# Attention of a hybrid encoder block by pairs of heads: V stationary in 64-column halves, denominators from summed tiles

## The chip, the cores and the metric

The kernel runs on the 8 cores of one Trainium2 chip. Cores 0 to 3 sit on one die, cores 4 to 7 on the other. All cores run the same program on their own data and exchange nothing; each of the four sequences is shared by two cores, which take alternate blocks of 128 queries. The metric is device microseconds of the slowest core. Before the change two runs are shown, 2163.88 us and 2232.65 us, with a median of 2198.27 us.

## The reference

One pre-norm layer for x of 4 x 8192 x 1024. From the normalised and modulated input it projects q, k, v (8 heads of 64), forget logits, two gate paths, the input of a state-space layer (S5) and two merge gates. The part that the change touches is attention with a decaying bias:

```python
s = einsum('bqhd,bkhd->bhqk', qb, kb) * scale        # causal blocks of 128 queries
s = s + F[:, :, q0:kend, None] - F[:, :, None, :kend] # F = cumsum(log_sigmoid(f))
s = where(s_idx <= t_idx, s, neg)
p = softmax(s, axis=-1)
y = einsum('bhqk,bkhd->bqhd', p, vb)
```

Behind it y_a = y * silu(z_a); the S5 output goes through gelu, a sigmoid gate (w_glu) and silu(z_b); then merged = sigmoid(g_a) * (y_a @ w_up_a) + sigmoid(g_b) * (y_b @ w_up_b), and the result is rmsnorm(x + gate * (merged @ w_out)).

## The kernel before

Each core owns 4096 queries in 8 chunks of 512. The program has two stages with a barrier between them.

`front` normalises and projects all 8192 tokens of the sequence and stores K, Q, V, the S5 input and the normalised input to DRAM. F is folded into K and Q as extra rows, so a score tile is one product over 70 rows (`KR = 70`): 64 of the head, 6 for the bias. V is stored with a column of ones behind its 64 columns (65 in all).

`stage2` runs three kinds of work woven together. **Attention** goes in 1056 slots. A slot is two score tiles of 128 keys x 512 queries of one head: two products with 128 keys stationary and 512 queries moving (line 1488, tile `a_S`, 70 rows), one exponential over both, 128 x 1024, on ACT (line 1676, `a_pT`), then eight products with 128 x 128 of `a_pT` stationary and the 65 columns of V moving (line 1511, tile `a_O`). The ones column gives the softmax denominator in column 64, so DVE needs one reciprocal of 128 x 4 and one multiplication per head (`head`, lines 1693 and 1697). Diagonal tiles get a mask by a product of 128 columns (line 1492). When the 8 heads of a chunk are done, PE turns the result to channels-on-partitions by transposes (unit "T", line 1571), DVE writes it to `yaS`, and SP's queue stores it. **S5** runs in the first third of the slots: units S, W, Y of products with 256 moving columns. **Dense units** (za, zb, glu, ga, gb, ua, ub, o) are the gates and output projections of a finished chunk, 336 products of 128 x 128 by 512 columns per chunk and 2,688 in all. Each unit takes 4 or 8 products into one PSUM bank, and ACT or DVE evicts it.

The order is made by `plan()`. Every unit has a size in products and a cost per product (0.22 for a dense one), and each slot has a credit: `rate` gives 0.22 while S5 runs, 0.36 for dense units as long as attention lasts, and 0.95 behind it. A unit starts no earlier than the eviction of the unit two before it (`due`), since dense work has two banks (`z_pf`) during attention and all eight afterwards. PE runs its list in order: in step `a` the scores of slot a + 1, the outputs of slot a - 1, then the dense products that the plan put there. ACT runs the exponential of slot a, then evictions; DVE runs what the plan put at each slot, by slot and by a priority within it. The waits that matter: scores of slot a + 1 wait for the exponential of slot a - 1 (two buffers `a_S`); the exponential of slot a waits for the scores and for the outputs of slot a - 3 (three buffers `a_pT`); outputs wait for their exponential; a dense unit waits for the eviction of its bank. SP's queue loads K and V in chunks of 1024 keys, four buffers deep. What the plan could not place in the 1056 slots runs behind the last of them, the tail, where only dense work is left.

## Time and profile before

| | us |
|---|---|
| median of the runs shown | 2198.27 |
| lowest, highest run | 2163.88, 2232.65 |
| profiled execution, span of the slowest core (core 5) | 2211.0 |
| spans of all cores in it | 2147.0 to 2211.0 |
| PE busy | 2029.0 (92%), 17,458 products |
| ACT busy | 1525.6 (69%) |
| DVE busy | 1052.3 (48%) |
| POOL busy | 370.7 (17%) |
| DMA | 301.93 MB, mean 137 GB/s |

The profiled execution's own time is given by its span of 2211.0 us, 12.7 us above the median of the runs shown. The shares are means over stages with different limits. In the page's forty slices PE is at 80 to 90 per cent nearly everywhere, and ACT is at 80 per cent or more only from the twelfth to the thirty-second slice, which is attention; in the last seven slices it is at a third or less. So the span is read in three stretches, the front up to about 620 us, attention up to about 1793 us, and the tail.

### The profile page before, as it was taken

Reading aid. Unit: us, or ns where it says so; the run is one execution under the profiler, and the core shown is the slowest. Engines: PE = TensorE matmul, PEld = TensorE weight load, DVE = VectorE, ACT = ScalarE, POOL = GpSimd, SP = SyncE. Lnnn points to the kernel's source line nnn. Section 1 sums busy time; section 2 is a strip of 40 time slices with the busy share of each in tenths; the row PEclk is TensorE's granted clock in tenths of the full one; section 3 lists DMA queues with packets and bytes.
Section 4 is the critical chain, followed back from the end, with each engine's and each line's share of the span. In section 5 each row is a group of like instructions: output and inputs, shape, how many; then the busy total and the mean of one; then the engine's idle time right before and its main releaser. Section 6 shows DMA issues by size and latency. Waiting matters only on the chain.

```text
span 2211.0 us, 50519 instructions; the slowest of 8 cores (2147.0 to 2211.0 us)
## 1 busy us (share of the span) xinstructions
PE 2029.0 (92%) x17458; PEld 1088.8 (49%) x17458; DVE 1052.3 (48%) x1889; ACT 1525.6 (69%) x1977; POOL 370.7 (17%) x455
## 2 busy tenths in 40 slices
PE   5899998888889989899999899989999899999997
PEld 1455444443445555555555555555565454444442
DVE  5476777677646666563113211222123236446443
ACT  2455554566589999899999999998999853133231
POOL 2234334333123323221000100001000101011000
PEclk9899999999989999999999999999999899888887
DMA  9966696455758798655232424226232613031120
GB/s 245 205 177 183 181 279 196 116 181 158 205 159 212 194 208 211 186 157 150 69 94 75 124 72 134 77 78 180 76 92 81 188 59 93 22 115 56 60 76 39
DMA packets 157972, 301.93 MB, mean 137 GB/s; under 512 B 24744, under 2 KB 90696, under 8 KB 154504
## 3 DMA queue, kind: packets, MB, share of 16 engines
...
## 4 chain that ended last, share of the span: by engine, by line
PE 59%; ACT 6%; DMA 3%; issue 3%; DVE 1%; SPq 0%; POOL 0%; DVEq 0%; ACTq 0%; POOLq 0%
PE a_S L1488 20%; PE a_O L1511 9%; PE z_pf L1611 9%; PE a_S L1611 5%; ACT a_pT L1676 4%; PE z_pf L1597 3%; DMA a_V<-V_d 3%; PE z_pf L1582 3%; PE a_O L1611 2%; PE a_S L1597 2%; PE a_S L1582 2%; PE a_O L1597 1%; PE a_O L1582 1%; PE z_pf L1541 1%; PE a_S L1492 1%
## 5 line engine op out<-in xcount | busy, mean ns | idle before, releaser
L1676 ACT ACTIVATE a_pT<-a_S 128x1024 bf16<-128x1024 f32 x1056 | 1036.7, 1025 | 65.5 <-PE a_O L1511 22.3
L1488 PE MATMUL a_S<-a_Q,a_K 70*128 70x512 bf16 (+3 forms) x2304 | 648.5, 366 | 80.8 <-ACT a_pT L1676 41.3
L1511 PEld LDWEIGHTS a_O<-a_V,a_pT 128*128 128x128 bf16 x8448 | 398.0, 98 | 227.1 <-issue 16.1
L1511 PE MATMUL a_O<-a_V,a_pT 128*128 128x65 bf16 x8448 | 435.4, 194 | 0.2 <-ACT a_pT L1676 0.2
L1488 PEld LDWEIGHTS a_S<-a_Q,a_K 70*128 70x128 bf16 x2304 | 192.5, 98 | 289.8 <-issue 204.4
...
L659 PE MATMUL p_pf<-p_hT,wu 128*128 128x512 bf16 x512 | 127.6, 406 | 27.0 <-DVE p_Q L818 13.9
L1785 DVE SCALAR_TENSOR_TENSOR z_t<-z_th,z_pf 128x512 f32<-128x512 bf16 x70 | 48.1, 687 | 186.2 <-PE z_pf L1597 185.6
L482 POOL TENSOR_SCALAR p_hn<-p_x,p_rstd 128x1024 bf16<-128x1024 f32 x32 | 102.8, 3213 | 195.0 <-DVE p_rstd L834 194.6
L1693 DVE RECIPROCAL a_rec<-a_O 128x4 f32<-128x4 f32 x64 | 11.8, 185 | 244.5 <-PE a_O L1511 244.5
L633 PE MATMUL p_pf<-wv,p_hT 128*128 128x512 bf16 x512 | 123.6, 385 | 4.6 <-DVE p_V L817 2.4
L659 PE MATMUL p_pf<-p_hT,wk 128*128 128x512 bf16 x512 | 119.2, 385 | 0.0
L1611 PE MATMUL z_pf<-z_hT,z_wgb 128*128 128x512 bf16 x336 | 103.3, 401 | 0.0
L659 PEld LDWEIGHTS p_pf<-p_hT,wu 128*128 128x128 bf16 x512 | 51.6, 103 | 96.4 <-issue 49.0
L1582 PE MATMUL z_pf<-z_wo,z_mg 128*128 128x512 bf16 x272 | 82.6, 392 | 0.0
L686 ACT ACTIVATE p_V<-p_pf 128x512 bf16<-128x512 f32 x44 | 26.5, 604 | 81.4 <-PE p_pf L633 81.4
L1668 ACT ACTIVATE z_th<-a_S 128x512 bf16<-128x512 f32 x38 | 22.5, 597 | 82.2 <-PE a_S L1611 70.8
L659 PEld LDWEIGHTS p_pf<-p_hT,wk 128*128 128x128 bf16 x512 | 49.6, 99 | 53.6 <-issue 3.2
L633 PEld LDWEIGHTS p_pf<-wv,p_hT 128*128 128x128 bf16 x512 | 47.9, 99 | 55.3 <-issue 8.2
L1642 ACT ACTIVATE z_junk<-z_x 128x1024 bf16<-128x1024 f32 x32 | 33.7, 1053 | 59.3 <-DVE z_x L1798 59.2
L686 ACT ACTIVATE p_uT<-p_pf 128x512 bf16<-128x512 f32 (+1 forms) x44 | 25.6, 586 | 68.3 <-PE p_pf L659 67.9
L696 ACT ACTIVATE p_hn<-p_x 128x1024 bf16<-128x1024 f32 x64 | 67.5, 1057 | 3.9 <-DMA p_x<-x 3.9
...
## 6 DMA issues: line engine op xcount, KB each, us to landing
a_K<-K_d SPq DMA_DIRECT2D x288, 140.0 KB
a_V<-V_d SPq DMA_DIRECT2D x288, 130.0 KB
...
```

Of the source, the lines that this page charges most:

```text
L482: pool.tensor_scalar(out=hn[s % 2][:, t, :], in0=xt[:, t, :], scalar1=rstd[s % 2][:, t:t + 1], scalar2=None, op0=ALU.mult).then_inc(s_hnp, 1)
L633: mm = pe.matmul(p_t[:], lhsT=h_t[:, kc, fc * 128:(fc + 1) * 128], rhs=wv[:, kc, :], start=(kc == 0), stop=(kc == 7))
L659: mm = pe.matmul(p_t[:], lhsT=wt[:, kc, fc * 128:(fc + 1) * 128], rhs=h_t[:, kc, :], start=(kc == 0), stop=(kc == 7))
L686: return act.activation(out=dst, in_=src, func=AF.Copy, scale=scale)
L696: act.activation(out=hn[s % 2][:, t, :], in_=xt[:, t, :], func=AF.Square, accum_out=ss[s % 2][:, t:t + 1]).then_inc(s_sq, 1)
L1488: mm = pe.matmul(S[a % 2][:, c0:c0 + nq * 128], lhsT=k_t[:, k0:k0 + 128], rhs=q_t[:, i0 * 128:(i0 + nq) * 128], start=(j == 0), stop=(not ...
L1511: mm = pe.matmul(o3[:, i0 + t, :], lhsT=pT[a % 3][:, c0:c0 + 128], rhs=v_t[:, kt - 8 * c, :], start=new, stop=ends)
L1582: mm = pe.matmul(p, lhsT=merged[:, kc, t * 128:(t + 1) * 128], rhs=wo[:, kc, fh * 512:(fh + 1) * 512], start=(kc == 0), stop=(kc == 7))
L1597: mm = pe.matmul(p, lhsT=wt[:, kc, fc * 128:(fc + 1) * 128], rhs=y[:, kc, :], start=(kc == 0), stop=(kc == 3))
L1611: mm = pe.matmul(p, lhsT=wt[:, kc, fc * 128:(fc + 1) * 128], rhs=hTb[b % 2][:, kc, :], start=(kc == 0), stop=(kc == 7))
L1676: act.activation(out=pT[a % 3][:], in_=S[a % 2][:], func=AF.Exp).then_inc(s_exp, 1)
L1785: v.inc(dve.scalar_tensor_tensor(out=t_[:], in0=thb[2 * (fc % 2) + k][:], scalar=1.0, in1=banks[W.bank[name, b, fc]], op0=ALU.add, op1=ALU ...
```

## The change

The change makes a slot one tile of 128 keys for the two heads of a pair (w = 0 to 3), so the number of slots stays 1056 and an exponential still covers 128 x 1024.

- **Outputs.** V of one head, 128 keys x 64 columns, is stationary in one half of the array's columns and 512 columns of `a_pT` move; the other head goes to the other half. Two products (64 output partitions each) replace eight. The result lands with channels on partitions in one bank (`a_Y`, single), so the transposes go, and so does the ones column of V. DVE copies `a_Y` out once per unit (four units per chunk, `unit_out`), and the first outputs of a unit wait for that copy; the plan puts them one step later.
- **Denominators** are products of their own (`denominators`, tile `a_D`): ones in 16 of 64 stationary columns, again in two halves. They are taken of one slot's `a_pT` up to slot 300 (`DIRECT`), of the sum of two slots up to slot 480 (`BY_TWO`), of four slots behind it; the last three slots of a unit are a pair and a single. There are 296 singles, 150 pairs and 115 fours, 561 groups. The sums are additions of 128 x 1024 bf16 on DVE (`sums`, tile `a_sum`), 1 for a pair and 3 for four: 495.
- **Normalisation** per chunk: DVE copies `a_D`, inverts it in four pieces, splits it into two bf16 halves; PE spreads it over partitions with `sel` (unit "R", 4 of 2 products), DVE multiplies (`scaled`).
- **All products in halves.** With `SPLIT_S` and `SPLIT_F` every score, mask, S5 and dense product that the plan places before the end of attention is written as two products of 64 stationary columns, each with its own weight load, with the same moving columns (`mm`). In the tail they stay whole.
- **Plan.** The credit for dense units becomes 0.36, 0.47 and 0.52 for the three ranges of slots. Chunks are taken in the order 0, 7, 6, ..., 1. `a_pT` has five buffers, and the exponential of slot a also waits for the sum or denominator that reads slot a - 5.
- **Smaller.** The four strided copies per chunk (`natural`, line 1754) go, with the reordering in the access pattern of `zb` instead. K and V come in chunks of 512 keys of two heads, as many transfers as before (288 each). The store of a finished chunk moves from SP's queue to ACT's, as four transfers. The front writes V without ones.

```diff
+DIRECT = 300
+BY_TWO = 480
+RATE_1, RATE_2, RATE_4 = 0.36, 0.47, 0.52
+SPLIT_S = True
+SPLIT_F = True
...
+def den_groups(W):
+
+
+    W.groups, W.group_of = [], {}
+    ring = 0
+    prev = 0
+    for u in range(32):
+        o, f, e = u // 4, W.first[u], W.last[u]
+        full = list(range(f, e - 2))
+        sets = []
+        while full:
+            head = u % 4 == 0 and o >= 1 and full[0] < f + 6
+            n = 1 if full[0] < DIRECT and not head else 2 if full[0] < BY_TWO or head or len(full) < 4 else 4
+            sets.append(full[:n])
+            full = full[n:]
+        sets += [[e - 2, e - 1], [e]]
+        for ss in sets:
+            n, b = len(ss), ss[-1]
+            G = Ctx()
+            G.slots, G.id, G.chunk, G.w = ss, len(W.groups), o, u % 4
+            G.pieces = W.slots[b][2]
+            G.bufs = []
+            if n == 1:
+                at = b + (2 if b == f else 1)
+            else:
+                G.bufs = [(ring + i) % NSB for i in range(n // 2)]
+                ring += n // 2
+                at = b + (4 if n == 4 else 3)
+                if b == e - 1:
+                    at = b + 3
+            if u % 4 == 0 and o >= 1:
+                at = max(at, f + 5)
+            prev = at = max(at, prev)
+            G.at = at
+            for a in ss:
+                W.group_of[a] = G
+            W.groups.append(G)
+        W.den_end[u] = prev
+
...
-    size = {"S": (4, 0.11), "W": (4, 0.11), "Y": (7, 0.11), "T": (8, 0.06), "glu": (4, 0.22), "ua": (4, 0.22), "ub": (4, 0.22)}
+    size = {"S": (4, 0.11), "W": (4, 0.11), "Y": (7, 0.11), "R": (2, 0.22), "glu": (4, 0.22), "ua": (4, 0.22), "ub": (4, 0.22)}
     due = {}
+    turned = []
+    for G in W.groups:
+        n, b = len(G.slots), G.slots[-1]
+        if n >= 2:
+            dve.append((G.slots[1] + 1, 0, ("s", G.id, 0)))
+        if n == 4:
+            dve.append((b + 1, 0, ("s", G.id, 1)))
+            dve.append((b + 1, 0, ("s", G.id, 2)))
+    for u in range(32):
+        dve.append((W.last[u] + 1, 8, ("y", u)))
+    for o in range(NCH):
+        d = W.den_end[4 * o + 3] + 1
+        dve.append((d, 0, ("d", o)))
+        for i in range(4):
+            dve.append((d + i, 1, ("r", o, i)))
+        dve.append((d + 3, 1, ("hl", o)))
+        turned.append((d + 5, [("R", o, w) for w in range(4)]))
     def rate(s, kind):
-        return (0.22 if kind in ("S", "W", "Y") else 0.36) if s <= W.NSLOT else 0.95
+        if s > W.NSLOT or kind == "R":
+            return 0.95
+        if kind in ("S", "W", "Y"):
+            return 0.22
+        return RATE_1 if s < DIRECT else RATE_2 if s < BY_TWO else RATE_4
```

The products, the waits of PE and ACT, and DVE's new steps:

```diff
+            def mm(split, out, lhsT, rhs, start, stop):
+
+                if not split:
+                    return pe.matmul(out, lhsT=lhsT, rhs=rhs, start=start, stop=stop)
+                for k in (0, 64):
+                    m_ = pe.matmul(out[k:k + 64], lhsT=lhsT[:, k:k + 64], rhs=rhs, start=start, stop=stop)
+                return m_
+
...
+                for h in range(2):
                     for j, (kt, i0, nq, off, _) in enumerate(pieces):
+                        c0, k0 = h * 512 + off, (kt % 4) * 128
+                        k_t = Kc[chunk_at[o, w, kt // 4] % NKV]
+                        m_ = mm(SPLIT_S, S[a % 2][:, c0:c0 + nq * 128], k_t[:, h, k0:k0 + 128], Qb[u % 2][:, h, i0 * 128:(i0 + nq) * 128],
+                                j == 0, not masked and j == len(pieces) - 1)
...
+                if a == first[u] and u >= 1:
+                    pe.wait_ge(s_dve, dn["y", u - 1])
+                for j, (kt, i0, nq, off, _) in enumerate(pieces):
+                    v_t = Vc[chunk_at[o, w, kt // 4] % NKV]
+                    ends = a == last[u] and j == len(pieces) - 1
+                    for h in range(2):
+                        m_ = pe.matmul(Yp[h * 64:h * 64 + 64, i0 * 128:(i0 + nq) * 128], lhsT=v_t[:, kt % 4, h * 64:h * 64 + 64],
+                                       rhs=pT[a % NPT][:, h * 512 + off:h * 512 + off + nq * 128], start=(a == first[u]), stop=ends)
...
+            def denominators(G):
+                if G.id == 0 or W.groups[G.id - 1].chunk != G.chunk:
+                    pe.wait_ge(s_sel, 2)
+                    if G.chunk >= 1:
+                        pe.wait_ge(s_dve, dn["d", G.chunk - 1])
+                opens = G.id == 0 or W.groups[G.id - 1].chunk != G.chunk
+                closes = G.id == len(W.groups) - 1 or W.groups[G.id + 1].chunk != G.chunk
+                if len(G.slots) == 1:
+                    pe.wait_ge(s_exp, G.slots[0] + 1)
+                    src = pT[G.slots[0] % NPT]
+                else:
+                    pe.wait_ge(s_dve, dn["s", G.id, 0 if len(G.slots) == 2 else 2])
+                    src = sm[G.bufs[0]]
+                w1 = one_w[:, 48 - 16 * G.w:112 - 16 * G.w]
+                for j, (_, i0, nq, off, _) in enumerate(G.pieces):
+                    for h in range(2):
+                        m_ = pe.matmul(Dp[h * 64:h * 64 + 64, i0 * 128:(i0 + nq) * 128], lhsT=w1,
+                                       rhs=src[:, h * 512 + off:h * 512 + off + nq * 128], start=opens, stop=(closes and j == len(G.pieces) - 1))
+                m_.then_inc(s_den, 1)
```

```diff
-                if 1 <= a <= NSLOT:
-                    outputs(a - 1)
+                for s in (a - 2, a - 1):
+                    if 0 <= s < NSLOT:
+                        new = s in first[1:]
+                        if (s == a - 2 and new) or (s == a - 1 and not new):
+                            outputs(s)
+                for G in W.den_at[a]:
+                    denominators(G)
                 for _ in range(W.n_mm[a] if a < len(W.n_mm) else 0):
...
-                    if a >= 3:
-                        act.wait_ge(s_pv, 2 * (a - 2))
-                    act.activation(out=pT[a % 3][:], in_=S[a % 2][:], func=AF.Exp).then_inc(s_exp, 1)
+                    if a >= NPT:
+                        old = a - NPT
+                        G = W.group_of[old]
+                        act.wait_ge(s_pv, old + 1)
+                        if len(G.slots) == 1:
+                            act.wait_ge(s_den, G.id + 1)
+                        else:
+                            act.wait_ge(s_dve, dn["s", G.id, G.slots.index(old) // 2])
+                    act.activation(out=pT[a % NPT][:], in_=S[a % 2][:], func=AF.Exp).then_inc(s_exp, 1)
                 for key in W.act_at[a]:
                     step(key).then_inc(s_act, 1)
+                if a in W.store_at:
+                    o = W.store_at[a]
+                    act.wait_ge(s_dve, dn["R", o, 3])
+                    for w in range(4):
+                        act.dma_start(out=K.yaT_d[o, :, w, :], in_=yaS[o % 2][w]).then_inc(s_yst, 16)
...
+            def sums(gi, i):
+                G = W.groups[gi]
+                if i < 2:
+                    a0, a1 = G.slots[2 * i], G.slots[2 * i + 1]
+                    buf = G.bufs[i]
+                    dve.wait_ge(s_exp, a1 + 1)
+                    before = [H for H in W.groups[:gi] if buf in H.bufs]
+                    if before:
+                        dve.wait_ge(s_den, before[-1].id + 1)
+                        settled(0)
+                    v.inc(dve.tensor_tensor(out=sm[buf][:], in0=pT[a0 % NPT][:], in1=pT[a1 % NPT][:], op=ALU.add))
+                else:
+                    b0, b1 = G.bufs
+                    settled(0)
+                    v.inc(dve.tensor_tensor(out=sm[b0][:], in0=sm[b0][:], in1=sm[b1][:], op=ALU.add))
+
...
+                v.inc(dve.tensor_copy(out=Yn[o % 2][w], in_=Yp[:]))
+
+            def den_out(o):
+                dve.wait_ge(s_den, max(G.id for G in W.groups if G.chunk == o) + 1)
+                settled(0)
+                v.inc(dve.tensor_copy(out=den[:], in_=Dp[:]))
+
+            def invert(o, i):
+                settled(0)
+                cs = slice(i * 128, (i + 1) * 128)
+                v.inc(dve.reciprocal(out=den[:, cs], in_=den[:, cs]))
+
+            def halves(o):
...
+                v.inc(dve.tensor_copy(out=hi[:], in_=den[:]))
+                settled(0)
+                v.inc(dve.tensor_tensor(out=lo[:], in0=den[:], in1=hi[:], op=ALU.subtract))
...
+                v.inc(dve.tensor_tensor(out=yaS[o % 2][w], in0=Yn[o % 2][w], in1=banks[W.bank[key]], op=ALU.mult))
```

How it moves instructions: the first place is PE in the middle of attention, where a chunk's gates are being computed. Before (S0 and S1 are the score buffers, pT the exponentials, z_pf the dense banks):

```order
L1488 MATMUL a_S0<-a_Q2,a_K0 128x512 x2
L1511 MATMUL a_O1<-a_V0,a_pT0 128x65 x8
L1611 MATMUL z_pf0<-z_hT0,z_wga 128x512 x2
L1488 MATMUL a_S1<-a_Q2,a_K0 128x512
L1488 MATMUL a_S1<-a_Q2,a_K1 128x512
L1511 MATMUL a_O1<-a_V0,a_pT1 128x65 x8
L1611 MATMUL z_pf0<-z_hT0,z_wga 128x512
L1488 MATMUL a_S0<-a_Q2,a_K1 128x512 x2
L1511 MATMUL a_O1<-a_V0,a_pT2 128x65 x8
L1611 MATMUL z_pf0<-z_hT0,z_wga 128x512 x2
```

With the change, at a like place (a_Y the outputs, a_D the denominators):

```order
L1548 MATMUL a_S0<-a_Q0,a_K3 64x512 x4
L1584 MATMUL a_Y<-a_pT4,a_V3 64x512 x2
L1604 MATMUL a_D<-a_sum1,a_ones 64x512 x2
L1548 MATMUL z_pf0<-z_ybP,z_wgl 64x512 x2
L1548 MATMUL z_pf1<-z_hT0,z_wzb 64x512 x2
L1548 MATMUL a_S1<-a_Q0,a_K3 64x512 x4
L1584 MATMUL a_Y<-a_pT0,a_V3 64x512 x2
L1548 MATMUL z_pf1<-z_hT0,z_wzb 64x512 x6
L1548 MATMUL a_S0<-a_Q0,a_K0 64x512 x4
L1584 MATMUL a_Y<-a_pT1,a_V3 64x512 x2
L1548 MATMUL z_pf1<-z_hT0,z_wzb 64x512 x4
```

A slot's eight products of 65 columns became two of 512 in halves, a denominator comes in some slots, and each step holds two or three dense products (four or six halves) where it held one or two.

The second place is DVE, late in attention, where the up-projections (ua, ub: `z_t`, `z_mg`) are evicted. Before:

```order
L1785 SCALAR_TENSOR_TENSOR z_t0<-z_th0,z_pf0 128x512
L1785 SCALAR_TENSOR_TENSOR z_t1<-z_th1,z_pf1 128x512
L1791 TENSOR_TENSOR z_mg<-z_t0,z_t1 128x512
L1693 RECIPROCAL a_rec1<-a_O1 128x4
L1697 TENSOR_TENSOR a_yq1<-a_O1,a_rec1 128x4x64
L1785 SCALAR_TENSOR_TENSOR z_t2<-z_th2,z_pf0 128x512
L1785 SCALAR_TENSOR_TENSOR z_t3<-z_th3,z_pf1 128x512
L1791 TENSOR_TENSOR z_mg<-z_t2,z_t3 128x512
L1693 RECIPROCAL a_rec0<-a_O0 128x4
```

With the change:

```order
L1916 SCALAR_TENSOR_TENSOR z_t2<-z_th2,z_pf0 128x512
L1805 TENSOR_TENSOR a_sum1<-a_pT3,a_pT4 128x1024
L1916 SCALAR_TENSOR_TENSOR z_t3<-z_th3,z_pf1 128x512
L1922 TENSOR_TENSOR z_mg<-z_t2,z_t3 128x512
L1805 TENSOR_TENSOR a_sum2<-a_pT0,a_pT1 128x1024
L1809 TENSOR_TENSOR a_sum1<-a_sum1,a_sum2 128x1024
L1805 TENSOR_TENSOR a_sum0<-a_pT2,a_pT3 128x1024
L1805 TENSOR_TENSOR a_sum1<-a_pT4,a_pT0 128x1024
L1809 TENSOR_TENSOR a_sum0<-a_sum0,a_sum1 128x1024
L1805 TENSOR_TENSOR a_sum2<-a_pT1,a_pT2 128x1024
L1916 SCALAR_TENSOR_TENSOR z_t0<-z_th0,z_pf0 128x512
```

The sums of two and four slots stand between and ahead of the evictions that free the dense banks.

Counted over the whole order, 1,112 whole dense products stood in the 1056 slots before and 1,552 do now; behind the last slot 1,576 and 16 transposes stood before, and 1,136 and 8 of unit "R" do now. Up to the end of S5 (slot 359 before, 364 now) nearly no dense unit is placed in either.

## Rows read from the trace of the kernel before

**Rows 1.** spans in us and mean granted TensorE clock of two cores.

```profile
core 0: 2153.6 us, clock 0.975
...
core 5: 2211.0 us, clock 0.943
```

**Rows 2.** core 0 by stretch; busy us and count of each engine, clock, DMA.

```profile
core 0: us, PE busy (x) PEld busy (x) DVE busy (x) ACT busy (x) POOL busy (x), PEclk, DMA share, GB/s
625.00:1010.00 385.00, 350.97 (x4253) 214.15 (x4254) 243.25 (x380) 370.58 (x402) 106.88 (x166) 0.98 0.74 190
1010.00:1793.00 783.00, 748.11 (x8447) 443.87 (x8445) 189.46 (x320) 737.91 (x819) 36.91 (x56) 0.99 0.37 107
1793.00:2153.00 360.00, 342.88 (x1604) 155.18 (x1602) 204.79 (x286) 109.62 (x181) 32.94 (x54) 0.99 0.22 72
```

**Rows 3.** the last stretch of core 5, same columns.

```profile
1797.00:2211.00 414.00, 398.56 (x1584) 167.75 (x1581) 205.18 (x283) 109.11 (x179) 32.94 (x54) 0.83 0.19 63
```

**Rows 4.** timeline of PE, core 0, mid-attention: start us, us, line, tiles, count.

```profile
1401.29 0.60 PE L1488 MATMUL a_S<-a_Q,a_K 70*128 70x512 bf16 x2
1401.72 0.41 PE L1511 MATMUL a_O<-a_V,a_pT 128*128 128x65 bf16 x8
1401.96 0.60 PE L1611 MATMUL z_pf<-z_hT,z_wga 128*128 128x512 bf16 x2
1402.40 0.60 PE L1488 MATMUL a_S<-a_Q,a_K 70*128 70x512 bf16 x2
...
1407.17 0.22 PE L1492 MATMUL a_S<-msk,id_b 128*128 128x128 bf16 x1
1407.23 0.41 PE L1511 MATMUL a_O<-a_V,a_pT 128*128 128x65 bf16 x8
```

**Rows 5.** timeline of PE in the tail of core 0.

```profile
1903.88 3.62 PE L1611 MATMUL a_S<-z_hT,z_wza 128*128 128x512 bf16 x16
1907.34 1.89 PE L1611 MATMUL a_O<-z_hT,z_wza 128*128 128x512 bf16 x8
```

**Rows 6.** timeline of PE in the tail of core 5.

```profile
1951.57 2.27 PE L1611 MATMUL a_O<-z_hT,z_wga 128*128 128x512 bf16 x8
1953.66 2.28 PE L1611 MATMUL z_pf<-z_hT,z_wgb 128*128 128x512 bf16 x8
```

**Rows 7.** PE groups, core 0, 1010 to 1793: busy, mean | idle before.

```profile
L1488 PE MATMUL a_S<-a_Q,a_K 70*128 70x512 bf16 (+1 forms) x1532 | 420.4, 359 | 32.7 <-ACT a_pT L1676 18.8 <-DMA a_V<-V_d 9.2 <-issue 0.8
L1511 PE MATMUL a_O<-a_V,a_pT 128*128 128x65 bf16 x5512 | 282.3, 194 | 0.0
...
L1492 PE MATMUL a_S<-msk,id_b 128*128 128x128 bf16 x208 | 37.4, 220 | 0.0
```

**Rows 8.** ACT's exponential, core 0, 625 to 1010.

```profile
L1676 ACT ACTIVATE a_pT<-a_S 128x1024 bf16<-128x1024 f32 x368 | 356.9, 1022 | 13.4 <-PE a_S L1488 6.6 <-PE a_O L1511 4.2
```

**Rows 9.** ACT's exponential, core 0, 1010 to 1793.

```profile
L1676 ACT ACTIVATE a_pT<-a_S 128x1024 bf16<-128x1024 f32 x689 | 681.1, 1027 | 43.9 <-PE a_O L1511 19.0 <-PE a_S L1488 3.7 <-PE a_S L1492 1.3
```

**Rows 10.** timeline of ACT on core 0: an eviction, then three exponentials.

```profile
1404.97 0.60 ACT L1668 ACTIVATE z_th<-z_pf 128x512 bf16<-128x512 f32 x1
1405.45 3.12 ACT L1676 ACTIVATE a_pT<-a_S 128x1024 bf16<-128x1024 f32 x3
```

**Rows 11.** weight loads, core 0, 1010 to 1793.

```profile
L1511 PEld LDWEIGHTS a_O<-a_V,a_pT 128*128 128x128 bf16 x5512 | 256.7, 98 | 142.4 <-issue 4.7
```

**Rows 12.** DVE groups of the whole run, by shape.

```profile
L1785 DVE SCALAR_TENSOR_TENSOR z_t<-z_th,z_pf 128x512 f32<-128x512 bf16 x70 | 48.1, 687 | 186.2 <-PE z_pf L1597 185.6 <-DVE z_t L1785 0.5
L1791 DVE TENSOR_TENSOR z_mg<-z_t 128x512 bf16<-128x512 f32 x64 | 44.3, 692 | 7.1 <-DVE z_t L1785 1.2
...
L1733 DVE COPY z_x<-z_pf 128x512 f32<-128x512 f32 x32 | 22.1, 691 | 67.9 <-PE z_pf L1560 67.6
...
L828 DVE TENSOR_TENSOR s_big<-s_big 128x800 f32<-128x800 f32 x2 | 2.0, 994 | 0.2
```

**Rows 13.** the store of a finished chunk, on SP's queue.

```profile
L1374 SPq DMA_DIRECT2D yaT_d<-a_yaT x7: 343/381/1432, 886.3 to 1782.2; - x7
```

370 lines of the change are left out of this document (181 added, 189 removed).

## The prediction

> **What bounds the kernel now.** I read the spans by core first [rows 1]. Core 5, the slowest, needs 2211.0 us and core 0 2153.6 us. The busy times by stretch follow, on core 0, whose clock is even [rows 2]: behind a front of 625 us come 385 us of attention with S5 beside it, 783 us of attention with dense units beside it, and a tail of 360 us. The exponentials of the first two stretches number 368 and 689 [rows 8, 9]. In stretch 1 ACT is busy for 371 of 385 us, so ACT bounds it. In stretch 2 PE is busy for 748 and ACT for 738 of 783 us: both are nearly full. In the tail PE works at one product after the other.
>
> Busy time of PE is not its work, so I take its prices from starts. In the tail of core 0, 16 products start within 3.46 us [rows 5]: 0.216 us each. In attention two scores take 0.43 us, the eight outputs 0.24 us (1401.72 to 1401.96), two dense products 0.44 us, and the slot from 1401.29 to 1402.40 follows without a gap [rows 4]. A masked product of 128 columns takes 0.06 us. From these prices stretch 2 holds 688 x 0.43 = 296 for scores, 688 x 0.24 = 165 for outputs, 1,112 x 0.216 = 240 for dense products, 208 x 0.06 = 12 for masks and some 7 for transposes: 720 us of PE work in 783. The 63 us left are waits for the exponential, 18.8 us, and for K and V, 9.2 us [rows 7], a clock of 0.99, and gaps that the records smear. On ACT an exponential costs about 1.0 us in a row and an eviction 0.48 us [rows 10].
>
> **What the change moves.** *Outputs.* Two half products of 512 columns replace eight of 65. If the two halves run side by side, the pair costs what one whole product costs, 0.216 us, against 0.24 us: only 0.024 us is won per slot, 17 us in stretch 2 and 9 us in stretch 1. No row shows two half products; the bounds are 0.216 us (full overlap) and 0.432 us (none) a pair. I take full overlap, since the halves share neither columns of the array nor output partitions.
>
> *Denominators* are new work for PE. By the order there are about 320 groups in stretch 1 and 240 in stretch 2, at up to 0.216 us: 69 and 52 us. So outputs and denominators together cost more PE time than the old outputs: +60 us in stretch 1, +35 us in stretch 2. Putting V in the stationary place does not by itself relieve PE.
>
> *Dense products.* 440 move from the tail into stretch 2. There they cost 440 x 0.216 = 95 us of PE; in the tail they free 95 us on core 0 and, at the 0.261 us of core 5 (8 in 2.09 us [rows 6]), 115 us there. Core 0's tail was granted 0.99 of 2.4 GHz, core 5's 0.83 [rows 2, 3].
>
> *Stretch 1.* PE: 368 x 0.43 = 158 for scores, 80 outputs, 69 denominators, 480 S5 products of half length 52, masks and unit R 7: 366 us, against 385 us that ACT sets. The cover is 19 us, so the new work is hidden, barely. With PE at 95% its jitter meets ACT's; bounds 0 and +20, I take +10 us.
>
> *Stretch 2.* PE: 296 + 149 + 52 + 1,552 x 0.216 = 335, masks 12, R 10: 854 us, where ACT needs 688 x 0.98 + 113 evictions x 0.48 + 16 squares of 1.0 + table loads, under 765 us. PE is the bound. What it loses besides lies between 0 and the 63 us of before; ACT has more room than before, and a_pT has five buffers, so I take half, 31 us: 885 us, +102 us. In it I count DVE's delay: a sum of two and the one of sums stand ahead of an eviction that frees a dense bank.
>
> *DVE.* The sums: 448 in stretch 2. An addition of 512 f32 takes 692 ns and one of 800 takes 994 ns [rows 12], so 1024 elements take 1.23 us at that rate and 0.69 us at double rate. No row shows a two-input bf16 addition between SBUF tiles; I take 0.69 us, as 16-bit data halves the bytes, and keep 1.23 us for a rival. 448 x 0.69 = 309 us beside the other DVE work, 189 us grown by 1.4 = 265 us: 574 of 885 us, which PE covers. At 1.23 us it is 816 us. The copy of a_Y (0.69 us [rows 12]) has a step's time, 1.2 us, before the next unit needs the bank, so I price it at nothing; without this cover it costs 31 x 0.69 = 21 us.
>
> *Store of a chunk.* It leaves SP's queue, whose K and V issues it no longer delays, for ACT's. An issue took 0.38 us on SP [rows 13]; four for seven chunks are 11 us on ACT, which is no longer the bound. The number of K and V transfers is the same and DMA is busy for a third of the time [rows 2], so rows of half the length cost nothing. The front only loses the ones of V: nothing.
>
> **Sum.** Core 0: +10 + 102 - 95 = +17 us. Core 5: +10 + 102 - 115 = -3 us, 2208 us on the execution profiled, which stands 12.7 us over the median of 2198.27 us. The mean of the two, +7 us, on the median gives **2206 us**: no change, since about 2% (44 us) is what a measurement of this kernel can tell from none. With the bounds of the terms (stretch 1 from 0 to +20, stretch 2 from +71 to +134, tail -95 to -115) this case reaches from -44 to +59 us: 2154 to 2257 us. The gain in the tail is paid back almost in full in attention, because PE was nearly full there and gets denominators on top.
>
> **One rule against the rows.** The weight load of a whole 128 x 128 tile never stands in the way: 5,512 loads with their 65-column products come every 0.030 us [rows 4, 11], though one load lasts 98 ns. For half-width loads there is no row. The Trainium skill ("TensorEngine Tiling (Array Packing)", Restrictions) says that column tiling switches the fast weight load off, which speaks against this change; "TensorE: Matmul & The Clock Gate" (LDWEIGHTS) prices 64 columns at 53 ns, an estimate by which two loads still fit beside a pair of 0.216 us. By that price laid open once a pair, 6,400 pairs, the sum would be some 320 us higher.
>
> **Rivals.**
>
> *A, forecast: halves side by side, PE the bound, gain and price cancel.* 2206 us, chance 0.42. For it: two stretches with the PE and ACT shares shown, and prices taken from starts.
>
> *B, slower: half-width loads are not hidden.* The place is PE in attention, about 2,100 pairs in stretch 1 and 4,300 in stretch 2 by the order. The price of a load lies between 0 and 98 ns [rows 11]; half of the columns, 49 ns a pair, gives 103 - 19 of cover + 211 = 295 us: 2500 us. It decides from about 7 ns a pair (44 us over 6,400), which no row excludes. Against it: whole loads hide completely. The rule just named is its basis. Chance 0.16, with smaller prices likelier than the full one.
>
> *C, slower: DVE's sums stand in the way.* At 1.23 us a sum DVE is at 816 of 885 us and two sums ahead of an eviction take 2.5 us, more than the 2.2 us that the unit between (four products at 2.4 a slot) lasts; with the eviction of 1.38 us [rows 12] PE waits some 1.6 us in about half of the 72 up-projection units, 58 us, and the exponential waits for sums too, as it needs them to reuse a_pT. I take 80 us: 2286 us. For it: DVE was 24% busy in stretch 2 [rows 2] and rises to 65% at the better price already. Chance 0.16.
>
> *D, the change does not do what it says: halves run one after the other.* Each pair costs 0.216 us more: 6,400 x 0.216 - 19 = 1,363 us: 3570 us. Nothing in the trace excludes it. Chance 0.04.
>
> *E, faster: PE loses nothing in attention.* Stretch 1 stays at ACT's 385 us, the five a_pT buffers end the waits for exponentials, and stretch 2 takes 854 us: +71 - 95 = -24 us on core 0, -44 us on core 5. More than 2% needs a bit more, from masks or groups with fewer columns than I charged (up to 20 us). 2145 us. Against it: the 63 us that stretch 2 loses today. Chance 0.19.
>
> *F, slower: the denser attention is granted core 5's 0.83.* 854 us of PE become 1,029 us: +146 more, 2350 us. Against it: attention was granted 0.98 and 0.99 with PE at 95% busy [rows 2]. Chance 0.03.
>
> **Chances.** Within 2%: 0.36 of A, and 0.02 each of B, C and E: 0.42. Faster: 0.01 of A and 0.17 of E: 0.18. Slower: 0.05 of A, 0.14 each of B and C, 0.07 of D and F: 0.40. The range runs from 2130 us (E) to 2400 us, which takes in C, F and the smaller prices of B; D and the full B are left out.
>
> **What would show it.** A is right if the last exponential comes some 110 us later and the tail is some 95 us shorter on an undisturbed core. Pairs of halves that start every 0.216 us show the overlap; 0.22 to 0.27 is B, 0.43 is D. A sum near 0.69 us and PE's waits for DVE under 20 us speak against C. The prediction is wrong if PE's price of a slot is not 0.43 + 0.216 + a denominator + the dense products, since all else hangs on that.

## The result, and the profile after

The changed kernel takes 2257.7 us (2252.0 and 2263.3); the two runs of the kernel before took 2163.9 and 2232.7 us. In some runs one die is granted a lower clock and the time is longer, and 2232.7 us is taken for such a run; ratios and times below are of the undisturbed runs, and of direct370, whose profile was disturbed behind stretch 1, only that stretch is used. The ratio on record is 1.045, with a 95% interval of 1.040 to 1.050 (2257.7 over 2163.9 alone is 1.043). The change makes the kernel slower, by some 95 us. The forecast was 2206 us, no change.

The spans of the changed kernel by core:

```profile
core 0: 2238.2 us, clock 0.974
core 7: 2262.3 us, clock 0.967
die 0 (median of its cores): 2246.0 us, clock 0.970
die 1 (median of its cores): 2248.1 us, clock 0.972
```

Both dies are even. Core 5 of the kernel before had its tail at a granted clock of 0.83 [rows 3]; the tails of all eight cores of the changed kernel are granted 0.97 or 0.98, so the part of the forecast that rested on core 5's tail has nothing to stand on.

Busy time by stretch on core 0 of the changed kernel (us and count for each engine, then clock and DMA), cut where [rows 2] were cut: at the first exponential, at that of slot 369, and behind the last:

```profile
605.00:1058.00 453.00, 412.21 (x4226) 256.62 (x4228) 289.36 (x429) 382.24 (x402) 106.20 (x164) 0.96 0.63 166
1058.00:1964.00 906.00, 871.84 (x8613) 550.35 (x8611) 551.39 (x786) 779.61 (x867) 46.37 (x71) 0.99 0.32 98
1964.00:2238.00 274.00, 249.19 (x1134) 112.28 (x1154) 151.04 (x208) 80.06 (x132) 24.11 (x40) 0.98 0.21 72
```

Stretch 1 is 453 us where it was 385, stretch 2 is 906 where it was 783, and the tail 274 where it was 360. ACT, which bounded stretch 1, is now busy for 382 of 453 us there. In stretch 2 PE is busy for 872 of 906 us.

The costliest groups on the page (busy, mean of one | idle time before them and what ended it):

```profile
L1778 ACT ACTIVATE a_pT<-a_S 128x1024 bf16<-128x1024 f32 x1056 | 1064.7, 1024 | 205.4 <-PE a_S L1548 133.3
L1548 PE MATMUL a_S<-a_Q,a_K 70*64 70x512 bf16 (+3 forms) x4608 | 681.4, 369 | 65.0 <-DMA a_V<-V_d 37.3
L1805 DVE TENSOR_TENSOR a_sum<-a_pT 128x1024 bf16<-128x1024 bf16 x380 | 263.0, 692 | 288.2 <-ACT a_pT L1778 162.7
L1548 PEld LDWEIGHTS a_S<-a_Q,a_K 70*64 70x64 bf16 x4608 | 285.5, 112 | 246.1 <-issue 144.6
L1604 PE MATMUL a_D<-a_sum,a_ones 128*64 128x512 bf16 (+2 forms) x594 | 109.6, 363 | 17.7 <-DVE a_sum L1805 17.1
```

ACT stands idle ahead of the exponentials for 205 us in all, 133 of them for the scores. A bf16 sum of 128x1024 takes 692 ns, the better of the two prices that the prediction weighed. A weight load of half the columns takes 112 ns, no less than the 98 ns of a whole one [rows 11], and twice the 53 ns that the prediction worked out by the Trainium skill ("TensorE: Matmul & The Clock Gate", LDWEIGHTS); here the measurement decides.

PE, core 0, a slot of stretch 1 with S5 products in it, and the start of the next (start, us, tiles, count):

```profile
747.26 0.41 PE L1584 MATMUL a_Y<-a_pT,a_V 128*64 128x512 bf16 x2
747.48 0.41 PE L1604 MATMUL a_D<-a_pT,a_ones 128*64 128x512 bf16 x2
747.69 0.41 PE L1548 MATMUL z_pf<-z_mg 128*64 128x256 bf16 x4
747.91 0.63 PE L1548 MATMUL a_S<-a_Q,a_K 70*64 70x512 bf16 x4
748.34 0.41 PE L1584 MATMUL a_Y<-a_pT,a_V 128*64 128x512 bf16 x2
```

The pair of outputs starts at 747.26 and the pair of denominators at 747.48: 0.216 us a pair, so the halves run side by side and no load lies open. Over some 3,600 pairs of 512 columns in stretch 2 of core 0 the median from start to start is 0.215 us. A slot with S5 products takes PE 748.34 - 747.26 = 1.08 us, five pairs at 0.216, a little more than the exponential with its gap.

For the comparisons I cut each core's trace at the starts of exponential 0, 369 and 1055 and took the median over the eight cores. This table serves all that follows (times in us; those of thin kernels leave work out, as their expectations say). Each ratio is to the runs of the kernel before that were made beside that kernel; for the experiments their medians are 2159 to 2162 us.

| kernel | time, median | ratio to before, 95% | stretch 1 | stretch 2 | tail |
|---|---|---|---|---|---|
| before | 2163.9 | 1 | 388 | 786 | 361 |
| changed | 2257.7 | 1.045 [1.040, 1.050] | 453 | 908 | 276 |
| scores_whole | 2423.6 | 1.121 [1.117, 1.124] | 494 | 1038 | 276 |
| dense_whole | 2407.3 | 1.114 [1.110, 1.118] | 479 | 1031 | 276 |
| den_thin | 2225.9 | 1.030 [1.027, 1.033] | 446 | 883 | 275 |
| sums_thin | 2205.9 | 1.022 [1.020, 1.024] | 433 | 878 | 275 |
| direct0 | 2288.0 | 1.058 [1.055, 1.062] | 482 | 908 | 275 |
| direct370 | 2250.1 | 1.042 [1.041, 1.044] | 442 | | |
| arg_later | 2259.1 | 1.047 [1.044, 1.049] | 448 | 910 | 276 |
| turn_thin | 2241.3 | 1.037 [1.034, 1.041] | 446 | 901 | 273 |
| turn_spread | 2235.9 | 1.036 [1.033, 1.038] | 435 | 908 | 276 |
| rate_037 | 2278.1 | 1.055 [1.052, 1.057] | 454 | 833 | 374 |
| before_rate045 | 2141.9 | 0.993 [0.991, 0.995] | 387 | 831 | 299 |
| before_rate055 | 2175.5 | 1.009 [1.006, 1.012] | 390 | 895 | 266 |

For sums_thin the time is the mean of two runs. The front is left out of the table: it ends at 622 us (median) in the profile of the kernel before, at 612 us in that of before_rate055, whose front is the same, and at 608 to 616 us in the others but direct370.

By the table the change costs +65 us in stretch 1, +122 in stretch 2 and -86 in the tail, 101 us in all; the front of the profiled run before was 12 us longer, so the times differ by less.

### The profile page after: what moved, and what is told of

It reads as the page before. It is cut to its first block, busy times and chain, and to the rows that moved or that the text cites. A ratio compares the mean times of both kernels' runs of the same rounds, so it can differ in the third digit from the quotient of the medians.

```text
span 2262.3 us, 53140 instructions; the slowest of 8 cores (2238.2 to 2262.3 us)
## 1 busy us (share of the span) xinstructions
PE 2060.3 (91%) x17148; PEld 1180.7 (52%) x17148; DVE 1405.6 (62%) x2338; ACT 1549.7 (69%) x1977; POOL 367.7 (16%) x453
## 4 chain that ended last, share of the span: by engine, by line
PE 54%; DVE 7%; DMA 5%; issue 4%; ACT 2%; ACTq 0%; SPq 0%; DVEq 0%; POOL 0%; POOLq 0%
PE a_S L1548 18%; PE z_pf L1548 15%; PE a_Y L1584 8%; DMA a_V<-V_d 5%; PE a_S L1546 4%; PE a_D L1604 4%; PE z_pf L1546 2%; ACT a_pT L1778 2%; DVE a_sum L1805 1%; PE a_Y L1546 1%; PE a_D L1546 1%; DVE z_x L1939 1%; DVE a_den L1827 1%; DVE z_x L1849 0%; DVE z_x L1855 0%
## 5 line engine op out<-in xcount | busy, mean ns | idle before, releaser
L1778 ACT ACTIVATE a_pT<-a_S 128x1024 bf16<-128x1024 f32 x1056 | 1064.7, 1024 | 205.4 <-PE a_S L1548 133.3
L1548 PE MATMUL a_S<-a_Q,a_K 70*64 70x512 bf16 (+3 forms) x4608 | 681.4, 369 | 65.0 <-DMA a_V<-V_d 37.3
L1805 DVE TENSOR_TENSOR a_sum<-a_pT 128x1024 bf16<-128x1024 bf16 x380 | 263.0, 692 | 288.2 <-ACT a_pT L1778 162.7
L1584 PE MATMUL a_Y<-a_pT,a_V 128*64 128x512 bf16 (+3 forms) x2304 | 430.8, 367 | 3.9 <-DVE a_yn L1817 3.9
L1548 PEld LDWEIGHTS a_S<-a_Q,a_K 70*64 70x64 bf16 x4608 | 285.5, 112 | 246.1 <-issue 144.6
L1584 PEld LDWEIGHTS a_Y<-a_pT,a_V 128*64 128x64 bf16 x2304 | 155.9, 110 | 91.7 <-issue 11.2
L1604 PE MATMUL a_D<-a_sum,a_ones 128*64 128x512 bf16 (+2 forms) x594 | 109.6, 363 | 17.7 <-DVE a_sum L1805 17.1
L1604 PE MATMUL a_D<-a_pT,a_ones 128*64 128x512 bf16 (+1 forms) x656 | 120.8, 364 | 0.0
L1548 PE MATMUL z_pf<-z_hT,z_wga 128*64 128x512 bf16 x608 | 94.3, 378 | 0.0
L1548 PE MATMUL z_pf<-z_hT,z_wgb 128*64 128x512 bf16 x608 | 94.1, 378 | 0.0
L1809 DVE TENSOR_TENSOR a_sum<-a_sum 128x1024 bf16<-128x1024 bf16 x115 | 79.6, 692 | 12.7 <-DVE a_sum L1805 0.9
```

Source lines behind the costliest of these rows:

```text
L1548: m_ = pe.matmul(out[k:k + 64], lhsT=lhsT[:, k:k + 64], rhs=rhs, start=start, stop=stop)
L1584: m_ = pe.matmul(Yp[h * 64:h * 64 + 64, i0 * 128:(i0 + nq) * 128], lhsT=v_t[:, kt % 4, h * 64:h * 64 + 64], rhs=pT[a % NPT][:, h * 512 + o ...
L1604: m_ = pe.matmul(Dp[h * 64:h * 64 + 64, i0 * 128:(i0 + nq) * 128], lhsT=w1, rhs=src[:, h * 512 + off:h * 512 + off + nq * 128], start=open ...
L1778: act.activation(out=pT[a % NPT][:], in_=S[a % 2][:], func=AF.Exp).then_inc(s_exp, 1)
L1805: v.inc(dve.tensor_tensor(out=sm[buf][:], in0=pT[a0 % NPT][:], in1=pT[a1 % NPT][:], op=ALU.add))
L1809: v.inc(dve.tensor_tensor(out=sm[b0][:], in0=sm[b0][:], in1=sm[b1][:], op=ALU.add))
```

## The experiments

The diffs are cut to the lines that matter; slots and blocks are counted in the order in which attention takes them.

Two theories stood at the start. P: PE is the bound in attention and pays 0.216 us for every pair, so the loss is products. W: in stretch 1 the loss is waits, for DVE's sums above all.

### Widths: scores whole, and dense products whole

```
-SPLIT_S = True
+SPLIT_S = False
```

> The changed kernel with the scores at whole width (two products of 512 columns a slot as before the change), all else in halves. Theory P: two whole products cost what two pairs of halves cost, 0.43 us a slot, so the time stays within 10 us of 2252 to 2263 us. Rival S (a switch between whole and half width costs PE time): two switches in each of 1,056 slots, at 0.03 us a switch 63 us longer, about 2320 us. Rival H: half-width loads cost, the time falls by 20 us or more, since 4,200 of the loads become 2,100.

2423.6 us, 166 us more than the changed kernel. The other kernel sets SPLIT_F instead.

> The changed kernel with the dense and S5 products inside attention at whole width again (128 columns of the array), scores, outputs and denominators still in halves. Theory P (PE is the bound in attention and pays 0.216 us for every pair of halves as for every whole product): the number and the length of the products stay, so the time stays within 10 us of the changed kernel's 2252 to 2263 us. Rival S (going from halves to whole width and back costs PE something each time): about 1,000 slots hold dense products, two switches in each; at 0.03 us a switch that is 60 us longer, about 2320 us. Rival H (a half costs more than is seen, by its weight loads): about 2,000 products in attention become whole, and the time falls by 20 us or more.

2407.3 us, 150 us more. Both times rival S is right, at a price several times the one that it named. PE, core 0 of scores_whole, one slot and the start of the next:

```profile
1431.50 0.60 PE L1546 MATMUL a_S<-a_Q,a_K 70*128 70x512 bf16 x2
1432.03 0.41 PE L1584 MATMUL a_Y<-a_pT,a_V 128*64 128x512 bf16 x2
1432.27 0.60 PE L1548 MATMUL z_pf<-z_hT,z_wgb 128*64 128x512 bf16 x4
1432.80 0.60 PE L1546 MATMUL a_S<-a_Q,a_K 70*128 70x512 bf16 x2
```

Two whole scores should take 0.43 us and take 0.53; the pair of outputs behind them takes 0.24 instead of 0.216; the two pairs of dense products ahead of the next whole score take 0.53 instead of 0.43. The slot is 1.30 us for what costs 5 x 0.216 = 1.08 us in one width. Two switches cost 0.22 us, 0.11 us each. The slot is no exception: in stretch 2 of core 0 the first product behind a change of width starts 0.31 us after the one before it, in either direction and over some 600 cases each, and the second after 0.23 to 0.24 us. Over 1,056 slots two switches are 232 us; 171 us of it appear in the two stretches. That the rest is covered, where PE has idle time anyway, is argued and not shown. So outputs in halves force all of attention into halves; that by itself costs nothing, since a pair of halves among halves takes the 0.216 us of a whole product among whole ones.

### Denominators: products, then sums

The groups inside a unit multiply 16 columns of each head only:

```
+ if thin:
+     m_ = pe.matmul(Dp[h*64:h*64+64, i0*128:i0*128+16], lhsT=w1, rhs=src[:, h*512+off:h*512+off+16], ...)
```

> The changed kernel with 450 of the 561 denominator groups computed on 16 columns instead of 512 (282 of them in stretch 1, 168 in stretch 2; the rest of the denominators is left out), every wait and every sum of DVE kept. Theory P (PE is the bound, the denominators' products are paid in full): 450 x (0.216 - 0.055) = 72 us shorter, 45 us of it in stretch 1, 27 us in stretch 2; about 2185 us. Rival W (attention is held by waits for DVE's sums, for outputs copied from PSUM, for K and V; PE's products have cover): less than 20 us shorter, 2240 us or more. Between: in stretch 1 only what lies above ACT's 1.04 us a slot is won.

2225.9 us, 32 us less. In stretch 2 25 us go, where 168 x (0.216 - 0.055) = 27 were expected: there a product costs its full price, as theory P has it. In stretch 1 7 us go of 45: there the products are nearly covered, and their number is not what stretch 1 loses. Core 0 of den_thin, its two stretches:

```profile
613.00:1060.00 447.00, 383.64 (x4232) 234.26 (x4233) 289.45 (x430) 377.41 (x402) 105.93 (x163) 0.95 0.63 165
1060.00:1940.00 880.00, 843.74 (x8596) 536.74 (x8594) 550.17 (x786) 775.82 (x866) 46.43 (x71) 0.99 0.34 100
```

PE's busy time in stretch 1 falls from 412 to 384 us and the stretch stays near 450. Then DVE's sums of the same groups were cut too:

```
- out=sm[buf][:], in0=pT[a0 % NPT][:], in1=pT[a1 % NPT][:]
+ out=cut(sm[buf]), in0=cut(pT[a0 % NPT]), in1=cut(pT[a1 % NPT])
```

> As den_thin, and the same 450 denominator groups are now also summed by DVE on 16 columns of each head instead of 512 (the rest of the sums is left out too); every wait stays. It is to be set against den_thin (2226 us; medians over the cores: stretch 1 446 us, stretch 2 883 us). Theory D (in stretch 1 DVE's queue is late, not PE's products: S5's chain and the sums stand in one line, and PE and ACT wait behind it): stretch 1 gets at least 20 us shorter than den_thin's. Theory P (PE's products and the granted clock alone set the pace): no change in stretch 1, none in stretch 2 beyond 5 us.

Stretch 1 gets 13 us shorter than den_thin's, stretch 2 5 us: a part of theory D, short of its 20 us. Sums count in stretch 1 although only 46 of the 495 lie there by the plan.

### Where the sums begin

```
-DIRECT = 300
+DIRECT = 0
```

> The changed kernel with pairs of tiles summed from the first slot on (DIRECT = 0), so 187 denominator groups instead of 319 before slot 369 and 178 sums of 0.69 us on DVE there instead of 46. Theory P: 132 pairs of products fewer, 132 x 0.216 = 29 us shorter in stretch 1, about 2229 us. Rival W (DVE's chain in stretch 1, S5 on DVE beside the sums, is what is late): 132 x 0.69 = 91 us more work on DVE in stretch 1, where it is busy for 270 of 452 us; sums come later, PE's waits for a_sum grow from 12.5 us there, and the time is the same or up to 30 us longer.

2288.0 us, 30 us more, all of it in stretch 1 (453 to 482 us). Fewer products on PE, more on DVE: slower, so beside S5 a sum on DVE costs more than the pair of products that it saves. On core 0, within 612 to 1058 us, ACT's exponential waits 36.1 us for sums in direct0 and 17.2 us in the changed kernel. The other direction, with the dense products held in their slots:

```
-DIRECT = 300
-RATE_1, RATE_2, RATE_4 = 0.36, 0.47, 0.52
+DIRECT = 370
+RATE_1, RATE_2, RATE_4 = 0.47, 0.47, 0.52
```

> The changed kernel with single denominators up to slot 370 instead of 300, and the rate of dense products beside them raised so that the dense products keep their slots. 30 groups more and 31 sums fewer, all in the last 70 slots of stretch 1. Theory D (sums that come late behind S5's DVE work are what stretch 1 loses): the waits of 1 to 4 us at the sums after slot 300 go, stretch 1 gets 10 to 25 us shorter. Theory P (products on PE set the pace): 30 x 0.216 = 6.5 us longer.

Stretch 1 takes 442 us, 11 less, with 30 groups more on PE. The slots 317 to 369, where sums had stood, fall from 1.27 to 1.12 us each. The time is 8 us less (2250.1), which the overlapping intervals of the two ratios do not tell from none.

### A wait at the head of DVE's queue

```
- dve.append((e + 1, 2, ("arg", key[1])))
+ dve.append((e + 2, 2, ("arg", key[1])))
```

> The changed kernel with the first DVE step on S5's result (it copies PE's third product group from PSUM) planned one slot later, and ScalarE's tanh and the store with it. Theory D1 (this copy stands at the head of DVE's queue, waits there for PE, 75 us in stretch 1, and the sums behind it are late for PE, which waits 16.6 us for them, and for ACT, which waits 17.2 us): stretch 1 gets 15 to 35 us shorter. Theory D2 (the sums are late because DVE has too much to do around them, not because it waits): less than 5 us either way. Theory P: no change.

2259.1 us, no change, and stretch 1 5 us shorter. D1, the wait as the cause, falls; 75 us of idle time that DVE spends ahead of this copy harm little. The result fits D2 and theory P alike; what speaks for DVE's work against P is direct0.

### The turn between blocks of queries

A turn is where attention goes from one block of 512 queries to the next. The longest wait of PE for a sum lies at the second turn, behind slot 264. DVE, core 0 of the changed kernel, with the rows between left out:

```profile
926.71 0.69 DVE L1822 COPY a_den<-a_D 128x512 f32<-128x512 f32 x1
927.50 0.95 DVE L1827 RECIPROCAL a_den<-a_den 128x128 f32<-128x128 f32 x1
...
929.35 0.95 DVE L1827 RECIPROCAL a_den<-a_den 128x128 f32<-128x128 f32 x1
930.41 0.69 DVE L1853 TENSOR_TENSOR z_x<-z_x 128x512 f32<-128x512 f32 x1
931.21 1.23 DVE L1855 TENSOR_TENSOR_SCAN z_x<-mag,z_x 128x512 f32<-128x512 f32 x1
932.61 0.76 DVE L1864 TENSOR_TENSOR z_mg<-z_x,z_hT 128x256 bf16<-128x256 f32 x2 [0.17 <-DVE z_x L1855]
933.47 0.69 DVE L1805 TENSOR_TENSOR a_sum<-a_pT 128x1024 bf16<-128x1024 bf16 x1
```

The sum at 933.47 stands behind a copy, two of the reciprocals and S5's chain, in a row without a gap. PE (start, and the idle time before it) meanwhile, and its granted clock in three windows (the seventh number behind the length is the clock):

```profile
934.31 0.64 PE L1604 MATMUL a_D<-a_sum,a_ones 128*64 128x512 bf16 x2 [3.95 <-DVE a_sum L1805]
934.71 1.09 PE L1548 MATMUL a_S<-a_Q,a_K 70*64 70x512 bf16 x4
935.56 0.67 PE L1584 MATMUL a_Y<-a_pT,a_V 128*64 128x512 bf16 x2
```

```profile
922.00:931.00 9.00, 7.27 (x76) 3.97 (x72) 7.86 (x12) 7.62 (x9) 2.13 (x4) 1.00 0.93 306
931.00:935.00 4.00, 0.69 (x4) 0.53 (x6) 3.52 (x6) 0.74 (x1) 0.00 (x0) 0.74 0.82 257
935.00:948.00 13.00, 11.31 (x78) 5.94 (x76) 9.20 (x13) 6.11 (x8) 3.19 (x5) 0.69 0.33 100
```

PE stands for 3.95 us, and then works at a granted 0.69 of 2.4 GHz for 13 us: in part of that time at the lower level of 1.2 GHz, where the four halves of the scores take 0.85 us (934.71 to 935.56) instead of 0.43. 13 us at 0.69 are 4.0 us of full clock lost, so the stop is paid about twice, as far as PE is the bound behind it. The experiment with the sums moved (turn_spread, below) agrees: stretch 1 is granted 0.98 there, as a median over the cores, against 0.96.

Reciprocals on 16 columns of 128:

```
- cs = slice(i * 128, (i + 1) * 128)
+ cs = slice(i * 128, i * 128 + 16)
```

> The changed kernel with each of the four reciprocals at the end of a block of 512 queries taken on 16 columns instead of 128 (0.95 us each in the changed kernel; the rest of the reciprocals is left out), every wait kept. Theory T (at the turn from one block to the next DVE has a copy of the denominators, four reciprocals, two roundings and four products in one row with S5's chain; the sums stand behind it, PE stops for 4 us and is then granted half the clock for a while): the two turns that lie in stretch 1 get 3 to 6 us each cheaper, slots 20 to 81 below 1.25 us a slot (1.30 in the changed kernel) and slots 264 to 317 below 1.25 (1.32); stretch 1 is 6 to 14 us shorter. Theory P (products alone): no change.

Stretch 1 gets 7 us shorter and the whole 16 us (the intervals of the two ratios just touch). The slots 20 to 81 fall to 1.21 us, as expected; the slots 264 to 317 to 1.30 only, so the reciprocals are not all of that turn. Stretch 2, with the other turns, gets 8 us shorter, which nothing had foretold.

Then the reciprocals were left whole and planned 8 slots later and 3 slots apart at the first two turns, on top of direct370:

```
+ lag, gap = (8, 3) if o < 2 else (0, 1)
- dve.append((d + i, 1, ("r", o, i)))
+ dve.append((d + lag + gap * i, 1, ("r", o, i)))
```

> direct370 (2250 us) with the reciprocals of the first two turns planned 8 slots later and 3 slots apart, and all that follows them later too; nothing is left out. Theory T: the same 6 to 14 us are won as by the thin reciprocals, since sums no longer stand behind four reciprocals in a row: about 2240 us. Rival V (DVE has as much to do in all, so the lateness only moves to other sums): within 5 us of direct370.

2235.9 us, 14 us less than direct370 and 22 less than the changed kernel, with nothing left out; the slots 264 to 317 fall to 1.23 us. Theory T is right and V falls. Of the 14 us the traces show 7, in stretch 1 (442 to 435 us); where the others lie is not shown.

### The move of dense products

> The changed kernel with the rate of dense products in attention at 0.37 throughout: 432 fewer before the last slot, about as many dense products there as before the change (1,120 against 1,112), and 432 more in the tail. It undoes the move of dense work and keeps outputs, denominators and halves. Theory M (a pair costs 0.216 us wherever PE is the bound): the tail gets 93 us longer, stretch 2 shorter by 93 us less what ACT then sets (687 exponentials of 1.02 us and some 60 us of other work on ACT bound it at about 790 us; the sum for PE is 908 - 93 = 815): 2245 to 2275 us, no better and no worse than the changed kernel. Rival F (the dense products in attention are what makes denominators and waits late): stretch 2 gets more than 110 us shorter, the time falls under 2240 us.

```
-RATE_1, RATE_2, RATE_4 = 0.36, 0.47, 0.52
+RATE_1, RATE_2, RATE_4 = 0.37, 0.37, 0.37
```

2278.1 us, a little over the upper end of theory M: the tail is 98 us longer, stretch 2 76 us shorter. So the move wins some 20 us in the changed kernel, where theory M had none; without it outputs, denominators and halves cost +66 us in stretch 1, +47 in stretch 2 and +13 in the tail. Now the move alone, in the kernel before:

> The kernel before the change, with the rate at which dense products are put into attention raised from 0.36 to 0.45 of a slot's credit: 1,991 products instead of 1,704 before the last slot (287 more), and as many fewer in the tail. Theory M (a dense product costs 0.216 us wherever it is put, so moving it pays only where PE has idle time): the tail gets 287 x 0.216 = 62 us shorter, stretch 2 longer by 62 less what PE has idle there, 35 us at most: 0 to 35 us shorter in all, 2130 to 2165 us. Rival N (dense work beside attention fills attention's waits poorly and costs more there than in the tail): the same or up to 30 us longer. This tells which part of the changed kernel's loss comes from the move of dense products and which from outputs and denominators.

```
- return (0.22 if kind in ("S", "W", "Y") else 0.36) if s <= W.NSLOT else 0.95
+ return (0.22 if kind in ("S", "W", "Y") else 0.45) if s <= W.NSLOT else 0.95
```

2141.9 us: the fastest of all, 0.7% under the kernel before, small but clear of its interval, and 5% under the changed one. By the plan 280 of the 287 products are dense ones: they cost stretch 2 44 us (0.16 each, as PE's idle time takes some of them in) and save the tail 63 us.

> The kernel before the change with the rate of dense products raised from 0.36 to 0.55: 1,560 dense products in attention, as many as the changed kernel has (1,552), and 1,128 in the tail; outputs, denominators and widths as before the change. So this is the move of dense work alone. Theory M (0.216 us a product wherever PE is the bound): 448 more in attention, the tail 448 x 0.216 = 97 us shorter, stretch 2 at first filled in its idle time of 35 us, longer by 62 to 97 us: 0 to 35 us shorter than before, as 0.45 was (16 us shorter, tail 63 us shorter, stretch 2 44 us longer). Then all that the changed kernel loses, and some 15 to 35 us more, lies in outputs, denominators and their waits. Rival L (beyond what 0.45 filled, ScalarE's and DVE's dense work comes late in attention): slower than with 0.45, 2150 to 2180 us.

2175.5 us, 0.9% or 16 us slower than the runs of the kernel before beside it, in rival L's range. From 0.45 to 0.55 another 168 dense products move; stretch 2 gets 65 us longer, 0.38 us for each, and the tail only 32 us shorter. Core 0 of before_rate055 in stretch 2:

```profile
992.00:1885.00 893.00, 844.28 (x8862) 486.38 (x8861) 239.62 (x389) 777.58 (x866) 45.81 (x70) 0.98 0.35 101
```

PE is busy for 844 of 893 us there, and ACT has no more to do than in the changed kernel. PE's dense products wait 21 us for evictions on core 0, against 9 us in before_rate045, which is rival L's mechanism; why a product costs more than 0.216 us beyond that was not tested.

Set against this kernel, which has as many dense products in attention, the changed one loses 63 us in stretch 1, 13 in stretch 2 and 10 in the tail.

## Why the prediction was wrong, step by step

The measured 2257.7 us lie inside the range of 2130 to 2400 us, but that is luck in part: the upper half of the range was there for the rivals C, F and B, and the forecast's own case reached up to 2257 us only from a base that was too high. No change was forecast, and the kernel got 4.5% slower.

**Prices on PE: right.** Half products run side by side, 0.216 us a pair, so rivals B (loads that are not hidden) and D (halves one after the other) are out. A granted clock of 0.99 in stretch 2 puts F out. E, the faster case, needed stretch 1 to stay at ACT's pace, and falls with it. The prediction closed with the sentence that all else hangs on PE's price of a slot; the price held, and the time still came out differently. The rule on fast weight loads that the Trainium skill gives ("TensorEngine Tiling (Array Packing)", Restrictions) fits the row of loads in so far as half a load takes 112 ns against 98 for a whole one [rows 11]. It costs nothing here, since the pairs still start 0.216 us apart.

**Stretch 1: the step that failed.** The sum had 366 us of PE work under ACT's 385, "hidden, barely", and +10 us. Measured: +65. The comparison was of two totals over 369 slots. A part of what PE and ACT waited for there was DVE, of which the prediction asked only in stretch 2. By place (us a slot, then PE's granted clock, medians over the cores):

| slots | 0 to 20 | 20 to 81 | 81 to 142 | 142 to 264 | 264 to 317 | 317 to 369 |
|---|---|---|---|---|---|---|
| before | 1.13 | 1.01 | 1.03 | 1.05 | 1.13 | 1.03 |
| changed | 1.58 | 1.30 | 1.18 | 1.11 | 1.32 | 1.27 |
| sums_thin | 1.55 | 1.28 | 1.14 | 1.08 | 1.26 | 1.09 |
| turn_spread | 1.65 | 1.23 | 1.11 | 1.10 | 1.23 | 1.12 |
| clock, before | 0.78 | 1.00 | 1.00 | 1.00 | 0.94 | 1.00 |
| clock, changed | 0.84 | 0.96 | 0.98 | 0.99 | 0.93 | 0.95 |
| clock, turn_spread | 0.86 | 0.99 | 1.00 | 1.00 | 0.97 | 1.00 |

Only the slots 142 to 264 are what the forecast had in mind: 1.11 us, little more than five pairs (1.08), beside 1.05 of before, 8 us in all. The others hold waits, and are granted less of the clock. Core 0, 612 to 1058 us, what the exponential and the products waited for (total, times, longest):

```profile
ACT a_pT L1778 <- PE a_S L1548: 35.1, 57, 2.9
ACT a_pT L1778 <- DVE a_sum L1805: 17.2, 11, 3.8
PE a_D L1604 <- DVE a_sum L1805: 16.6, 12, 4.0
PE a_S L1548 <- DMA a_V<-V_d: 8.5, 8, 2.1
PE a_Y L1584 <- DVE a_yn L1817: 3.4, 4, 1.9
```

Shown by experiment: the late sums and turns. turn_spread takes 18 of the 65 us away with nothing left out (11 of them are direct370's), sums_thin 20 with products and sums cut. More of this kind is hardly left, as in turn_spread ACT's whole wait for sums is this (core 0, same window):

```profile
ACT a_pT L1779 <- DVE a_sum L1806: 1.2, 2, 0.6
```

Yet turn_spread still loses some 47 us in stretch 1. The traces say where; no experiment took these apart. Some 24 us lie in the first 81 slots. In the first 20 PE waits for K and V, in the changed kernel 0.37 us a slot (mean over the cores) or 7 us, where 9 are lost; the first block has units of five slots, so a new piece of K and V comes every 2.5 slots instead of every 4. The prediction had priced K and V at nothing. PE, core 0 of the changed kernel, rows between left out:

```profile
623.83 0.41 PE L1548 MATMUL a_S<-a_Q,a_K 70*64 70x512 bf16 x2 [1.21 <-DMA a_V<-V_d]
629.44 0.62 PE L1548 MATMUL a_S<-a_Q,a_K 70*64 70x512 bf16 x4 [1.01 <-DMA a_V<-V_d]
637.61 0.62 PE L1548 MATMUL a_S<-a_Q,a_K 70*64 70x512 bf16 x4 [2.15 <-DMA a_V<-V_d]
```

Some 16 us lie in the slots 81 to 264 and 317 to 369, where PE in turn_spread is busy for all but 0.03 us at most of a slot of 1.10 to 1.12 us: there PE's own pace, rather than ACT's, sets the slot. The products of the denominators are about half of it: without them (den_thin) the slots 142 to 264 take 1.08 us. The remaining 5 us are the turn at 264. The order of the blocks changed too, and was not tested by itself: the kernel before starts with a block of 244 slots and has one turn in stretch 1, the changed one starts with 20 slots and has two.

**Stretch 2: right in kind, 20 us short.** +102 predicted, +122 measured. Against PE's work of 854 us, at prices that held, the 906 us of core 0 leave 52 us for what PE loses besides, which the sum had put at 31. The denominators' 52 us are borne out by den_thin's 25 of 27, for 168 of the 240 groups. The move cost more than its products: 440 products at 0.216 us are 95, and the move alone, 448 of them, costs before_rate055 109 us there. Outputs and denominators, +35 in the sum, add 13 on top of that, or 47 on top of the dense products of before; the terms do not add up as if each stood alone.

**Tail: right, 9 us short.** -95 for core 0, -86 measured; the last turn, with a wait of 2.53 us for the roundings, was not priced. The -115 of core 5 rested on its clock of 0.83, which no tail of the changed kernel was granted, and should have had no part in the sum.

**DVE: price right, place wrong.** The sum takes 692 ns, and the copy of a_Y, priced at nothing, costs PE 3.9 us in all. Under 20 us of PE's waits for DVE were to speak against rival C: for sums alone they are 17.1 us on the page, for DVE in all 29.9 us on that core from 605 to 1970 us, so C was not cleared by its own sign. And the line was drawn too simply: ACT waits for the same sums, and the clock falls behind PE's stop. C's mechanism, sums in the way, is a part of the truth in stretch 1, not in stretch 2 where it was looked for, and not at its 80 us.

**The base.** The forecast was put on the median of 2163.9 and 2232.7 us, 2198 us; against 2164 us the +17 us of core 0 would have been 2181 us, further from 2257.7.
